# Last output tile in quarters, last store of h from ScalarE's queue, shorter routing chain

## The edit

The last half of the last output tile is made as two quarters of 256 columns, one after the other. Each quarter has its own sum (`x2_last`), turn, copy and two of the four remaining logit products; the copy of the third quarter is on ScalarE. The gains of h for the first three quarters' columns move to GpSimd. The last tile of h is stored from ScalarE's queue right after it is scaled, and ScalarE's first two splits of expert weights come behind that. In `route`, `selb` comes from one step over the ranks; `place` makes the key in one step from a base made earlier, and `slot_list` is one operation. Two or three warming products stand between the quarters where there were three.

```diff
@@ -36,6 +36,8 @@
...
 EPS = 1e-6
+NO_SLOT = 65536.0
+LAST_COLS = ((0, 512), (512, 256), (768, 256))
 RPB_R, RPB_C = 15, 31
@@ -394,6 +396,14 @@
...
         cmul(eng, link, o, x, y, [v(t, 512 * r, [P, 4], [16, 8], [1, 16]) for r in range(2)])
+
+    def x2_gain(eng, part):
+
+        n = NT - 1
+        o, w = LAST_COLS[part]
+        eng.wait_ge(sem("x2_last"), part + 1)
+        eng.tensor_tensor(v(h2, D * n + o, [1, w]), v(x_sb, D * n + o, [1, w]), v(gffb, o, [1, w]),
+                          MUL).then_inc(sem("h2_g"), 1)
@@ -513,9 +523,10 @@
...
         load_unit(0, 2, 5)
-        sp.wait_ge(sem("out_k"), NT)
+        sp.wait_ge(sem("out_k"), NT + 1)
         load_unit(1, 2, 6)
-        sp.wait_ge(sem("h2_out"), 16 * (NT + 2))
+        sp.wait_ge(sem("h2_out"), 16 * (NT + 1))
+        sp.wait_ge(sem("gf_in"), 64)
         sp.wait_ge(sem("logits"), NT)
@@ -823,22 +834,29 @@
...
-        def square_last(half):
+        def square_last(part):
             n = NT - 1
-            act.wait_ge(sem("x2" if half else "x2_half"), NT if half else 1)
-            act.activation(v(gfin, 512 * half, [1, 512]), v(x_sb, D * n + 512 * half, [1, 512]), ACT.Square,
-                           accum_out=v(stat, n if half else 56, [1, 1])).then_inc(sem("squares"), 1)
-            if not half:
-                act.wait_ge(sem("squares"), NT + 3)
-                act.activation(v(stat, 57, [1, 1]), v(stat, 56, [1, 1]), ACT.Identity, scale=0.25 / D,
-                               bias=v(stat, 49, [1, 1])).then_inc(sem("squares"), 1)
+            o, w = LAST_COLS[part]
+            act.wait_ge(sem("x2_last"), part + 1)
+            act.activation(v(gfin, o, [1, w]), v(x_sb, D * n + o, [1, w]), ACT.Square,
+                           accum_out=v(stat, (56, 58, n)[part], [1, 1])).then_inc(sem("squares"), 1)
+            if part < 2:
+                act.wait_ge(sem("squares"), NT + 3 + 2 * part)
+                act.activation(v(stat, (57, 59)[part], [1, 1]), v(stat, (56, 58)[part], [1, 1]), ACT.Identity,
+                               scale=0.25 / D, bias=v(stat, (49, 57)[part], [1, 1])).then_inc(sem("squares"), 1)
...
             act.activation(o, o, ACT.Exp).then_inc(sem("route_exp"), 1)
+
+        def x2_quarter():
+
+            act.wait_ge(sem("x2_turned"), 2 * NT)
+            act.copy(v(x2T, SEQ * 4 + P * (NT - 1), [SEQ, 2], [1, P]),
+                     pv(H2_BANK[1], 0, [P, 2], [1, P])).then_inc(sem("x2_took"), 1)
@@ -863,23 +881,28 @@
...
         act.activation(v(stat, 41, [1, 1]), v(stat, 48, [1, 1]), ACT.Sqrt)
+        square_last(1)
+        x2_quarter()
+        square_last(2)
+        roots(NT + 3, NT - 1, 1)
+        act.wait_ge(sem("last_root"), 1)
+        act.wait_ge(sem("h2_g"), 3)
+        act.activation(v(h2, D * (NT - 1), [1, D]), v(h2, D * (NT - 1), [1, D]), ACT.Identity,
+                       scale=v(stat, 24 + NT - 1, [1, 1])).then_inc(sem("h2_scaled"), 1)
+        act.wait_ge(sem("h2_scaled"), 1)
+        act.dma_start(h2_dram[P * (NT - 1):SEQ, :], v(h2, D * (NT - 1), [1, D])).then_inc(sem("gf_in"), 16)
         act.wait_ge(sem("last_out"), 3)
         unit_hi(0, 0, 1, 0)
-        square_last(1)
-        roots(NT + 3, NT - 1, 1)
-        act.wait_ge(sem("last_root"), 1)
-        act.wait_ge(sem("h2_g"), 2)
-        act.activation(v(h2, D * (NT - 1), [1, D]), v(h2, D * (NT - 1), [1, D]), ACT.Identity,
-                       scale=v(stat, 24 + NT - 1, [1, 1])).then_inc(sem("h2_scaled"), 1)
+        weights_exp(2, 2)
         unit_hi(1, 1, 1, 1)
-        weights_exp(2, 2)
...
             if isinstance(e, int) and e == 1:
-                act.wait_ge(sem("h2_out"), 16 * (NT + 2))
+                act.wait_ge(sem("h2_out"), 16 * (NT + 1))
+                act.wait_ge(sem("gf_in"), 64)
             if not isinstance(e, int) or e >= 2:
@@ -1398,6 +1421,12 @@
...
+        def key_base(n0, nn):
+
+            return dve.scalar_tensor_tensor(v(rt, 1060 + NHOT * n0, [NHOT, nn], [1, NHOT]),
+                                            v(selb, 16 * n0, [16, nn], [1, NHOT]), -NO_SLOT,
+                                            v(rt, 1128, [0, nn], [1, NHOT]), MUL, ADD)
+
         def route(n0, nn):
@@ -1414,27 +1443,40 @@
...
             link(dve.tensor_reduce(v(rt, 400 + x, [1, 20 * nn]), v(rt, r, [4, 20 * nn], [1, 4]), AX.X, ADD))
-            for j in range(2):
-                ins = dve.tensor_scalar(v(rt, 480 + 80 * j + x, [1, 20 * nn]), v(rt, 400 + x, [1, 20 * nn]), float(j),
-                                        None, ALU.is_equal)
+            link(dve.tensor_scalar(v(rt, 480 + x, [20, nn], [1, 4]), v(rt, 400 + x, [20, nn], [1, 4]), 0.0, None,
+                                   ALU.is_equal))
+            tiles = range(n0, n0 + nn)
+
+            def ranked(out, o, n, value, op):
+
+                return dve.scalar_tensor_tensor(v(out, o + 16 * n, [1, NG4], [NG4, PER]),
+                                                v(rt, 404 + 20 * n, [4, 4], [1, 4]), value,
+                                                v(rt, 480 + 20 * n, [1, 4], [0, 4]), op, MUL)
+
+            for n in tiles:
+                ins = ranked(selb, 0, n, 1.5, ALU.is_lt)
+            done(ins, "chosen")
+            if n0 == NT - 1:
+                key_base(n0, 1)
+            for n in tiles:
+                for j in range(2):
+                    ins = ranked(rt, 640 + 64 * j, n, float(j), ALU.is_equal)
             link(ins)
-            for j in range(2):
-                ins = dve.tensor_tensor(v(rt, 640 + 64 * j + 16 * n0, [16, nn], [1, NG4], [NG4, PER]),
-                                        v(rt, 480 + 80 * j + 4 + x, [20, nn], [4, 4], [1, 4]),
-                                        v(rt, 480 + x, [20, nn], [1, 4], [0, 4]), MUL)
+
+        def place_rows(n0, nn):
+
+            return dve.scalar_tensor_tensor(v(rt, 80 + 16 * n0, [16, nn], [1, 16]),
+                                            pv((6, 6, 5, 1)[n0], 0, [16, nn], [1, 16]),
+                                            float(NE), v(rt, 1040, [0, nn], [1, 16]), MUL, ADD)
+
+        def place(n0, nn):
+
+            dve.wait_ge(sem("places"), n0 if n0 else 1)
+            key = v(rt, 1060 + NHOT * n0, [NHOT, nn], [1, NHOT])
+            ins = dve.scalar_tensor_tensor(key, pv((6, 6, 5, 1)[n0], 0, [16, nn], [1, NHOT]), float(NE), key, MUL, ADD)
+            if n0 < NT - 1:
+                ins = place_rows(n0, nn)
             link(ins)
-            done(dve.tensor_tensor(v(selb, 16 * n0, [1, 16 * nn]), v(rt, 640 + 16 * n0, [1, 16 * nn]),
-                                   v(rt, 704 + 16 * n0, [1, 16 * nn]), ADD), "chosen")
-
-        def place(n0, nn):
-
-            dve.wait_ge(sem("places"), n0 if n0 else 1)
-            link(dve.scalar_tensor_tensor(v(rt, 80 + 16 * n0, [16, nn], [1, 16]),
-                                          pv((6, 6, 5, 1)[n0], 0, [16, nn], [1, 16]),
-                                          float(NE), v(rt, 1040, [0, nn], [1, 16]), MUL, ADD))
-            link(dve.scalar_tensor_tensor(v(rt, 1060 + NHOT * n0, [NHOT, nn], [1, NHOT]),
-                                          v(rt, 80 + 16 * n0, [16, nn], [1, NHOT]), 1.0,
-                                          v(selb, 16 * n0, [16, nn], [1, NHOT]), ADD, MUL))
@@ -1481,12 +1523,13 @@
...
-        def x2_gain(half):
-
-            n, o = NT - 1, 512 * half
-            dve.wait_ge(sem("x2" if half else "x2_half"), NT if half else 1)
-            dve.tensor_tensor(v(h2, D * n + o, [1, 512]), v(x_sb, D * n + o, [1, 512]), v(gffb, o, [1, 512]),
-                              MUL).then_inc(sem("h2_g"), 1)
+        def x2_last(part):
+
+            n = NT - 1
+            o, w = LAST_COLS[part]
+            xs = v(x_sb, D * n + o, [1, w])
+            dve.tensor_tensor(xs, pv((2, 3, 2)[part], 0, [1, w]), xs, ADD).then_inc(sem("x2_last"), 1)
+
@@ -1500,23 +1543,25 @@
...
         dve.wait_ge(sem("last_out"), 2)
-        x2_add(NT - 1, 0).then_inc(sem("x2_half"), 1)
-        x2_gain(0)
+        x2_last(0)
         dve.wait_ge(sem("logits"), 3)
...
         dve.wait_ge(sem("iotas"), 1)
+        link(key_base(0, NT - 1))
         place(0, 2)
...
         one_hot(1, 0, NT - 1)
+        dve.wait_ge(sem("out_k"), NT)
+        x2_last(1)
         weights(0, 2)
         one_hot(2, 0, NT - 1)
-        dve.wait_ge(sem("out_k"), NT)
-        x2_add(NT - 1, 1).then_inc(sem("x2"), 1)
-        x2_gain(1)
-        dve.wait_ge(sem("x2_turned"), 2 * NT)
-        dve.tensor_copy(v(x2T, SEQ * 4 + P * (NT - 1), [SEQ, 4], [1, P]), pv(H2_BANK[1], 0, [P, 4], [1, P])).then_inc(
+        dve.wait_ge(sem("out_k"), NT + 1)
+        x2_last(2)
+        x2_gain(dve, 2)
+        dve.wait_ge(sem("x2_turned"), 2 * NT + 1)
+        dve.tensor_copy(v(x2T, SEQ * 6 + P * (NT - 1), [SEQ, 2], [1, P]), pv(H2_BANK[0], 0, [P, 2], [1, P])).then_inc(
             sem("x2_took"), 1)
@@ -1529,9 +1574,8 @@
...
             dve.wait_ge(sem("hot_used"), e + 1)
```

(107 more changed lines are left out.)

## The program it belongs to

```python
merged = gates[:, :, 0] * (o_na @ w_br_na[l]) + gates[:, :, 1] * (o_s5 @ w_br_s5[l]) + gates[:, :, 2] * (o_xa @ w_br_xa[l])
x = x + merged @ w_out[l]
h2 = rms_norm(x, norm_ffn[l])
x = x + hierarchical_moe(h2, ...)
# hierarchical_moe
coarse = h @ w_coarse + b_coarse                      # 4 columns
_, grp = lax.top_k(coarse, 1)
fine = (h @ w_fine + b_fine).reshape(bsz, seq, 4, 4)  # 16 columns
top_v, top_i = lax.top_k(fine of the chosen group, 2)
w_top = softmax(top_v) * p_grp
a = silu(h @ w_gate[e]) * (h @ w_up[e]) * comb        # for each expert e
y = a @ w_down[e]
```

## Baseline

| | |
|---|---|
| median of 3 runs | 624.11 us (622.76 to 624.18) |
| span of the profiled execution | 620.5 us |
| busy share: TensorE, VectorE, ScalarE, GpSimd | 95%, 68%, 52%, 34% |
| mean granted TensorE clock | 0.990 |
| chain that ended last, by engine | PE 78%, DVE 8%, DMA 4%, SPq 4%, ACT 3%, issue 2% |
| moved | 111.62 MB, mean 180 GB/s |

### One profiled run, no edit

How to read it: one execution, slowest core, us unless ns; L and a number is a source line. 1 busy time by engine, 2 the same in 40 slices (tenths; PEclk the granted TensorE clock), 3 DMA queues, 4 the chain that set the end, 5 groups by cost and what they waited for, 6 DMA issues and landing times.

```text
span 620.5 us, 9153 instructions
## 1 busy us (share of the span) xinstructions
PE 592.2 (95%) x3210; PEld 474.2 (76%) x3210; DVE 421.4 (68%) x790; ACT 324.6 (52%) x539; POOL 212.4 (34%) x234
## 2 busy tenths in 40 slices
PE   6999999999999999999999999999799999999992
PEld 4888788879777767777777888887477788888871
DVE  4898314992487573554842379438789899999967
ACT  5864342231354434454253327234468899899863
POOL 3609987993000900000000000022643974751210
PEclk8999999999999999999999999999999999999997
DMA  9997424210452222122322335974599999999745
GB/s 305 158 243 189 111 69 137 80 57 1 122 151 68 69 77 77 53 69 68 102 69 68 100 91 138 306 287 168 161 350 410 383 379 384 391 380 384 253 108 179
DMA packets 89377, 111.62 MB, mean 180 GB/s; under 512 B 19629, under 2 KB 66895, under 8 KB 89336
## 3 DMA queue, kind: packets, MB, share of 16 engines
q1 hardware_dynamic: 79088, 93.61, 46.5%
q0 software_dynamic: 7280, 15.25, 9.4%
q10 hardware_dynamic: 2968, 2.22, 1.3%
HBM read 102.08 MB, written 14.75 MB: 188 GB/s over the span
## 4 chain that ended last, share of the span: by engine, by line
PE 78%; DVE 8%; DMA 4%; SPq 4%; ACT 3%; issue 2%; DVEq 0%; ACTq 0%
PE bank L1654 21%; PE bank L1656 21%; PE bank L1655 20%; DMA raw<-in_w_mem_kv 3%; PE bank L1836 2%; PE bank L1810 2%; PE bank L1823 2%; PE bank L2046 2%; DVE e_lo L1538 2%; PE bank L1771 1%; SPq L461 1%; DMA xf<-acc_scratch 1%; PE bank L1775 1%; PE bank L1956 1%; ACT e_hi L818 1%
## 5 line engine op out<-in xcount | busy, mean ns | idle before, releaser
L1016 DVE TENSOR_TENSOR w_lo<-raw,w_hi 128x1024 fp32r<-128x1024 f32 x55 | 74.0, 1346 | 105.0 <-ACT w_hi L567 104.5
L1654 PE MATMUL bank<-h_hi,w_hi 128*128 128x512 f32 x320 | 128.2, 401 | 0.2 <-DVE w_lo L1016 0.2
L1656 PE MATMUL bank<-h_hi,w_lo 128*128 128x512 f32 x320 | 124.9, 390 | 0.0
L1655 PE MATMUL bank<-h_lo,w_hi 128*128 128x512 f32 x320 | 124.6, 389 | 0.0
L1538 DVE TENSOR_TENSOR e_lo<-eraw,e_hi 128x2048 fp32r<-128x2048 f32 x47 | 106.9, 2301 | 5.4 <-ACT e_hi L818 5.2
L818 ACT CAST e_hi<-eraw 128x2048 fp32r<-128x2048 f32 x48 | 92.0, 1918 | 7.4 <-PE bank L1656 7.4
L567 ACT CAST w_hi<-raw 128x1024 fp32r<-128x1024 f32 x55 | 57.5, 1046 | 33.9 <-PE bank L1656 33.6
L1656 PEld LDWEIGHTS bank<-h_hi,w_lo 128*128 128x128 f32 x320 | 60.0, 188 | 13.0
L1654 PEld LDWEIGHTS bank<-h_hi,w_hi 128*128 128x128 f32 x320 | 60.2, 188 | 12.4 <-issue 0.7
L1655 PEld LDWEIGHTS bank<-h_lo,w_hi 128*128 128x128 f32 x320 | 60.2, 188 | 11.4
L2288 POOL TENSOR_TENSOR wcf<-wcf,prt 128x160 f32<-128x160 f32 x1 | 0.5, 457 | 195.5 <-DMA wcf<-in_moe_w_fine 195.5
(11 more groups left out here) (407 smaller groups left out, 1238.8 us busy)
## 6 DMA issues: line engine op xcount, KB each, us to landing
raw<-in_w_in SPq DMA_DIRECT2D x40, 512.0 KB, 3.8
eraw<-in_moe_w_gate SPq DMA_DIRECT2D x32, 512.0 KB, 12.0
eraw<-in_moe_w_up SPq DMA_DIRECT2D x32, 512.0 KB, 17.3
eraw<-in_moe_w_down SPq DMA_DIRECT2D x32, 512.0 KB, 12.9
raw<-in_w_out SPq DMA_DIRECT2D x8, 512.0 KB, 3.8
x_sb<-in_x SPq DMA_DIRECT2D x4, 512.0 KB, 5.2
raw<-in_w_mem_kv SPq DMA_DIRECT2D x4, 512.0 KB, 15.8
raw<-in_w_br_na SPq DMA_DIRECT2D x4, 512.0 KB, 3.4
```

The costliest lines, as they stand in the source:

```text
L1016: dve.tensor_tensor(v(l_, o, [1, 1024]), v(raw, 1024 * (c % RAW), [1, 1024]), raw32(v(h_, o, [1, 1024])), SUB).then_inc(sem("w_lo_done"), 1)
L1654: pe.matmul(dst, w[0], x[0], start=first, stop=False)
L1655: pe.matmul(dst, w[0], x[1], start=False, stop=False)
L1656: return pe.matmul(dst, w[1], x[0], start=False, stop=last)
```

## Forecast, written ahead of the run

One serial stretch between two TensorE-bound stages was taken as the bound; an earlier scaling and store start the gather about 2 us sooner, of which 1.9 us is kept: 624.1 to 622.2 us, range 620.6 to 624.6.

## Measured

New time over old: 1.0026, so close to no change.

The kernel after takes 625.97 us (median of 22 runs, 623.56 to 627.63), the kernel before 623.98 us (22 runs, 622.76 to 625.64). The ratio is 1.0026, with a 95% interval of 1.0017 to 1.0035: slower by about 2 us, or 0.26%. Forecast were 622.2 us and a gain.

The account below looks back on a forecast made before the run.

Parts of the forecast that it names:

- What bounds the stretch is a serial chain, and the first gather waits for the store, not for its index: Between last output tile and first expert: one serial stretch; index written by 439.00, gather starts at 441.50 us, after the store.
- Quarters bring the scaling of h forward by 0.4 us: Last output tile: 256-column steps halve a 3.1 us stretch, but only about 0.4 us kept for the scaling at 434.74.
- the queue on VectorE: Last output tile: the add queues behind the one-hots and the root follows the copy, so only about 0.4 us is kept.
- the late copy: Third quarter of the last output tile: its copy coming late would only shrink the gain; no size of its own.
- The shorter routing chain brings the first index forward by about 1.1 us in all: Routing: first index, 438.84 before, comes about 1.1 us sooner, at about 437.9, though the first gather does not wait for it.
- From ScalarE's queue the store lands 3.8 us after issue, and the gather starts 2 us sooner: Store of h's last tile: leaves at about 435.6, lands at 439.4 us; first gather starts about 2 us sooner.
- The weight loads move along, and the experts keep nearly all of it: Expert stage: weight loads held back by the gathers move too, so 1.9 us is kept, 624.1 to 622.2 us.
- The strongest way to a loss that was named, products of 256 columns at 0.19 us each: Quarters' 48 narrow products: TensorE ends 3.6 us later, store lands 1.6 us later, 625.7 us; about one in eight.

## Looking back

### Why the prediction was wrong

**The main cause.** The change made the kernel 2 us slower (625.97 against 623.98 us, ratio 1.0026 with interval 1.0017 to 1.0035) because TensorE's wait for the first expert's tokens grew from 2.4 to 4.2 us and its clock fell from 2.4 to 1.2 GHz in it. The first expert's first products then took 0.43 instead of 0.23 us. With 15 more warming products (their results are not used) in that wait and nothing else changed, the new kernel took 623.72 us, the same as the old one. With the same 15 in the old kernel the time stayed at 623.91 us; there they reached past the landing of the tokens and delayed the first expert by about 0.6 us, so the clock can be worth about that much in the old kernel, but not 2.25 us.

The wait grew from both ends. Counted from a product ahead of the change, the tokens were there 0.8 us later (63.0 against 62.2 us), and TensorE ran out of work 1.0 us sooner (58.8 against 59.8 us), because the routing work that its last products wait for ended sooner. The forecast had no term for this second part.

The tokens were late because the store of h that their gather waits for took 5.58 us instead of 3.3. The quarters had moved two expert weight loads of 1 MB each later, by 2.1 and 0.8 us when counted from the same product (43.2 and 47.6 us behind it before, 45.3 and 48.4 after), while the store left 1.3 us sooner, at 52.0. Before, the second load's transfers had all but ended 51.9 us behind that product, 1.4 us ahead of the store; after, 0.30 MB still moved in their queue when the store had been issued. With the second of them loaded behind the gathers, the same store landed in 3.28 us and the new kernel took 622.30 us. The old kernel gained nothing from that edit (623.47 us).

**"What bounds the stretch is a serial chain, and the first gather waits for the store, not for its index": right.** In the trace after, the profile names the store as what released the gather. The index was written by 439.7 us, the store landed at 442.81, and the gather started at 443.69.

**"Quarters bring the scaling of h forward by 0.4 us": wrong, they brought nothing.** Counted from a product ahead of the change, the scaling starts at 50.9 us instead of 50.7. From the last add to the scaling it did shrink, from 2.87 to 2.08 us. But the last add itself came 0.9 us later (48.8 against 47.9 us). TensorE's last product ended 0.8 us later (48.4 against 47.6): the 48 products of 256 columns cost about 0.2 us more than 24 of 512, the turn of the third quarter now stands between them (0.17), and TensorE waited 0.36 us for that quarter's sum, which stood behind the one-hot products on VectorE. The last sum stood behind one-hot products too, and these were late by a delay of about 0.5 us that VectorE met beside a product of h on GpSimd (the last section has its row):

```profile
433.51 0.55 DVE L1517 TENSOR_TENSOR hot<-slots,rt 128x384 bf16<-128x384 f32 x1
```

The third quarter's copy stood behind two table loads on ScalarE, which the chain of waits (start us, us, what) has on it:

```profile
429.57 1.28 ACT L853
...
431.09 1.28 ACT L883
...
433.32 0.27 ACT x2T L858
433.59 0.04 issue
433.63 0.62 PE bank L2023 x4
434.25 0.44 PE bank L1903 x2
434.69 0.23 PE bank L2015 x2
```

The products of the logits, the warming and the turn stood one after another in TensorE's queue. The forecast named the queue on VectorE and the late copy, and gave them too little.

**"The shorter routing chain brings the first index forward by about 1.1 us in all": right in size, and off the path.** Counted from the product ahead of the change, the first index starts at 53.8 us instead of 54.8. From the start of the route to the start of the one-hot products it is 2.28 us instead of 2.86 (436.12 to 438.40 against 435.15 to 438.01), the index itself took 0.2 us less behind them, and the route began 0.2 us sooner. It could buy nothing while the gather waits for the store. What it did bring forward was the end of TensorE's work ahead of the wait. With the late weight load out of the store's way, the new kernel took 622.30 us; the old kernel with nothing but the store moved took 622.29 us.

**"From ScalarE's queue the store lands 3.8 us after issue, and the gather starts 2 us sooner": the step that failed first.** It left 1.3 us sooner and took 5.58 us, so that the gather started 1.0 us later. The 4.1 us that the forecast read as the old store's landing are the time from its issue to the gather; it landed after 3.3 us, and the gather follows a landing by about 0.9 us. No row gave the 3.8 us: on nearly free DMA engines the gather started 4.15 and 4.41 us behind an issue from ScalarE's queue, in the new kernel 6.46 us. The old store had met idle DMA engines; the diff itself moved the waits that release the weight loads, and that was not put beside it. The store's move alone, in the old order, did what was forecast in kind: landed in 3.53 us, gather 1.2 us sooner, 622.29 us against 623.89 (interval of the ratio 0.9971 to 1.0003, so the size is not settled). The Trainium skill, DMA: Bandwidth & Descriptors, section "Issuing engines are not separate DMA queues", says that transfers started by different engines run on the same 16 DMA engines and interleave. By that rule another queue takes the store out of GpSimd's sequence, and not out of the weights' way; 5.58 against 3.28 us in one and the same queue agree.

**"The weight loads move along, and the experts keep nearly all of it": right for the length of the expert stage, wrong for its start.** From the first `act_a` (the end of an expert's first stage) to the last it is 139.7 us in both kernels. But a wait that grows has a second price, the clock, and the forecast had no term for it. In the new kernel's profile it is 1.9 us (11.5 instead of 9.6 us from the end of the wait to the first `act_a`), by the run with more warming 2.25 us. The Trainium skill, TensorE: Matmul & The Clock Gate, section "HAM oscillation — how this bites in real kernels", describes products that wait for a DMA and then start at the low clock; the trace agrees, with 0.50 granted behind the wait of 4.2 us.

**The strongest way to a loss that was named, products of 256 columns at 0.19 us each, did not happen.** They ran at 0.12 us each:

```profile
426.45 0.12 PE bank L1700
```

So 48 of them cost 5.8 us against 5.5 us for 24 wide ones. That its time, 625.7 us, is near the measured one is chance.

**What stays open.** The quarters and the routing chain were not run alone, nor the gains of h on GpSimd, which cost VectorE about 1.1 us at one small operation (1.30 instead of 0.17 us) and about 0.5 us at another. How often the clock falls at this wait in either kernel is not known: a profile is one execution, and the old kernel with the later of its two weight loads put behind the gathers shows the fall as well. The mean granted clock over whole executions points to falls in the old kernel too, and to fewer: 0.9900 (23 runs) and 0.9920 with 15 more warming products (12 runs), against 0.9881 (22 runs) and 0.9921 (12 runs) for the new kernel.

### What to carry to other kernels

When a transfer is moved to another queue, look at what else the DMA engines carry between its new issue and its landing, and at which waits of the same change move those other transfers. A landing time measured on idle engines is a lower bound. When a wait of TensorE grows by a microsecond or two ahead of a dense stage, look at the granted clock behind it before pricing the wait alone. Ask for both ends of the wait: a shorter chain that is off the critical path can end the work ahead of it sooner, and make the wait longer. Unused products that reach up to the end of the wait are a cheap test, and must not reach beyond it.

### What the runs showed of the hardware that was not expected

**A short operation of VectorE can last as long as one of GpSimd beside it.** With the gains of h on GpSimd, the timeline of the kernel after shows:

```profile
426.57 1.30 POOL L405 TENSOR_TENSOR h<-x_sb,gffb 128x512 f32<-128x512 f32 x1 [2.22 <-DVE x_sb L1531]
426.60 1.30 DVE L1439 TENSOR_TENSOR rt<-rt 128x5 f32<-128x5 f32 x1
```

In the kernel before the same operation on 5 columns took 0.17 us:

```profile
426.15 0.17 DVE L1410 TENSOR_TENSOR rt<-rt 128x5 f32<-128x5 f32 x1
```

It happened again beside the second gain, on 2 columns:

```profile
432.55 0.65 DVE L1500 TENSOR_TENSOR rt<-rt 128x2 f32<-128x2 f32 x1
```

The first delay fell into slack: the two products of `places` that it fed did not wait. The second went on: the one-hot products behind it ran from 433.51 to 434.06, and the last add started at 433.98, though its last product had ended at 433.58. The Trainium skill, SBUF — State Buffer, section "SBUF: two separate sides", says that GpSimd and VectorE share a port pair as an exclusive lock, which a VectorE operation with two SBUF inputs needs too when the GpSimd operation reads SBUF, and that the loser waits for the whole instruction. The trace agrees: both operations read SBUF alone, and both end at 427.9 us.

**The length of TensorE's wait does not settle alone whether the clock falls.** It fell after waits of 4.2, 5.6, 2.15 and 1.9 us, and stayed after 2.4, 1.1 and 0.9 us. In the two long waits it fell while TensorE did nothing (at 446.9 and 445.8 us), in the two short ones 0.9 and 0.5 us after TensorE had started again. In this case the longer wait goes with the lower mean clock over executions (0.9881 against 0.9900). In the new kernel the 7 executions with a mean clock of 0.986 or less took 626.31 to 627.63 us, the other 15 took 623.56 to 626.39 us; whether the fall at this wait is what spreads them no run here separates.

**On nearly free DMA engines the store landed in 3.1 to 4.1 us from GpSimd's queue and in 3.3 and 3.5 us from ScalarE's, and in 5.0 and 5.6 us beside weight loads still under way.** In the 6 us from 436 us on, the kernel after moved 1.25 MB where the kernel before moved 0.56 MB.
